# Attention scores written negated, with a running minimum in place of a maximum and its negation

### What does this kernel compute?

```python
s = jnp.einsum('bqhd,bqnhd->bhqn', q_r, k_r).astype(jnp.float32) * scale + bias[None]
p = jax.nn.softmax(s, axis=-1).astype(v.dtype)
return jnp.einsum('bhqn,bqnhd->bqhd', p, v_r)
```

### What does the change do?

The instruction that adds the bias now writes the sum negated and keeps a row minimum, which it writes where the negated maximum was. The second instruction, the wait ahead of it and its semaphore are gone, so ScalarE waits for the first one. The exponential reads its input with a factor of -1.

```diff
-        row_max = put("row_max", [P, P_SLOTS])
...
-        s_max = sem("s_max")
...
                 def exponent(j):
                     nk = TILES[j // 2][1] * P
-                    act.wait_ge(s_max, hp * 20 + (j + 1))
+                    act.wait_ge(s_added, hp * 20 + (j + 1))
                     u = j % P_SLOTS
-                    act.activation(p_sb[u][:, 0:nk], p_sb[u][:, 0:nk], ACT.Exp,
+                    act.activation(p_sb[u][:, 0:nk], p_sb[u][:, 0:nk], ACT.Exp, scale=-1.0,
                                    bias=neg_max[:, u:u + 1], accum_out=row_sum[:, u:u + 1])\
                        .then_inc(p_exp, 1)
...
                     dve.tensor_tensor_reduce(
                         out=p_sb[u][:, 0:nk], in0=bank(4 + j % 4, nk),
-                        in1=bias_of(j).rearrange("p r c -> p (r c)"), scale=1.0, scalar=-3.0e38,
-                        op0=ALU.add, op1=ALU.max, accum_out=row_max[:, u:u + 1]).then_inc(s_added, 1)
-                    dve.wait_ge(s_added, hp * 20 + (j + 1))
-                    dve.tensor_scalar(neg_max[:, u:u + 1], row_max[:, u:u + 1], -1.0, None, ALU.mult)\
-                       .then_inc(s_max, 1)
+                        in1=bias_of(j).rearrange("p r c -> p (r c)"), scale=-1.0, scalar=3.0e38,
+                        op0=ALU.add, op1=ALU.min, accum_out=neg_max[:, u:u + 1]).then_inc(s_added, 1)
```

### What does the profiler show before the change?

The page is one execution under the profiler, slowest core; times in us unless marked ns, Lnnn a source line. Parts: engine busy times, 40 slices in busy tenths (PEclk is TensorE's granted clock), DMA queues, the critical chain, the costliest instruction groups (busy, mean ns, idle before and its releaser), DMA issues.

```text
span 2562.7 us, 43088 instructions
## 1 busy us (share of the span) xinstructions
PE 2415.3 (94%) x17370; PEld 2074.8 (81%) x17370; DVE 1545.8 (60%) x2106; ACT 1256.9 (49%) x1794; POOL 400.9 (16%) x235
## 2 busy tenths in 40 slices
PE   7978998899999899199999999999999999999997
PEld 4666776677777687099999999999999999999996
DVE  3244324501101333678788888788888878887884
ACT  3024334400000211276677677677767767766773
POOL 1041221111121000302022102202201220220210
PEclk9989999899999999599999999999999999999999
DMA  8201110100101333378899789789889978988982
GB/s 192 41 25 38 37 22 6 41 25 25 49 25 33 142 140 136 110 250 269 281 300 299 264 297 317 267 288 333 274 278 309 296 264 299 316 275 282 318 273 77
DMA packets 348013, 481.40 MB, mean 188 GB/s; under 512 B 31634, under 2 KB 204329, under 8 KB 347856
## 3 DMA queue, kind: packets, MB, share of 16 engines
q1 hardware_dynamic: 340288, 453.74, 52.8%
q0 software_dynamic: 7568, 25.44, 4.8%
HBM read 453.78 MB, written 25.36 MB: 187 GB/s over the span
## 4 chain that ended last, share of the span: by engine, by line
PE 92%; DVE 4%; issue 1%; ACT 1%; DMA 0%; POOL 0%; SPq 0%; DVEq 0%; ACTq 0%; POOLq 0%
PE ps L1682 37%; PE ps L1399 27%; PE ps L1685 17%; PE ps L1605 4%; PE ps L1542 2%; PE ps L1672 1%; PE ps L1673 1%; DVE p_sb L1136 1%; PE ps L1497 1%; PE ps L1721 1%; PE ps L1534 1%; PE ps L1722 1%; DVE onaT L1148 1%; DVE top_i L1282 0%; DVE aff L1284 0%
## 5 line engine op out<-in xcount | busy, mean ns | idle before, releaser
L469 DVE TENSOR_TENSOR w_lo<-raw,w_hi 128x2048 bf16<-128x2048 f32 x380 | 868.1, 2287 | 181.7 <-ACT w_hi L920 181.4
L1682 PE MATMUL ps<-x_hl,w_hi 128*128 128x320 f32 x4096 | 728.1, 320 | 5.7 <-issue 5.7
L920 ACT ACTIVATE w_hi<-raw 128x2048 fp32r<-128x2048 f32 x384 | 731.7, 1906 | 0.0
L1682 PEld LDWEIGHTS ps<-x_hl,w_hi 128*128 128x128 f32 x4096 | 606.1, 189 | 6.2 <-issue 5.8
L1685 PE MATMUL ps<-x_b,w_lo 128*128 128x160 bf16 x4096 | 372.9, 234 | 0.0
L1682 PE MATMUL ps<-act_hl,w_hi 128*128 128x320 f32 x2048 | 350.8, 324 | 1.1 <-DVE act_hl L1345 1.1
L1682 PEld LDWEIGHTS ps<-act_hl,w_hi 128*128 128x128 f32 x2048 | 312.9, 195 | 3.2 <-DVE act_hl L1345 1.3
L1685 PEld LDWEIGHTS ps<-x_b,w_lo 128*128 128x128 bf16 x4096 | 271.3, 98 | 52.5 <-issue 0.2
L784 POOL DMA_INDIRECT y_out<-ye_p,idx_scatter x16 | 82.8, 5175 | 1113.6 <-DVE ye_s L1360 1045.9
L939 ACT ACTIVATE lows<-ps 128x320 f32<-128x320 f32 x256 | 112.0, 437 | 196.8 <-PE ps L1685 196.8
L893 ACT ACTIVATE sig<-ps 128x512 f32<-128x512 f32 (+1 forms) x48 | 25.3, 527 | 317.3 <-PE ps L1399 317.3
(11 more groups left out here) (200 smaller groups left out, 2626.4 us busy)
## 6 DMA issues: line engine op xcount, KB each, us to landing
raw<-in_w_g SPq DMA_DIRECT2D x64, 2048.0 KB, 9.8
raw<-in_w_u SPq DMA_DIRECT2D x64, 2048.0 KB, 9.8
raw<-in_w_d SPq DMA_DIRECT2D x64, 2048.0 KB, 11.5
m_raw<-in_w_in SPq DMA_DIRECT2D x16, 512.0 KB, 4.9
h_raw<-in_w_in SPq DMA_DIRECT2D x12, 512.0 KB, 4.2
x_in<-in_x SPq DMA_DIRECT2D x10, 512.0 KB, 4.6
x_res<-in_x SPq DMA_DIRECT2D x10, 512.0 KB, 4.0
y_out<-x SPq DMA_DIRECT2D x10, 512.0 KB, 2.9
```

The costliest lines, as they stand in the source:

```text
L469: engine.tensor_tensor(unit(w_lo, v), raw_half(v), unit(w_hi, v).bitcast(F32), ALU.subtract)\
L920: act.activation(unit(w_hi, w), raw_half(w), ACT.Copy).then_inc(hi_ready, 1)
L1682: pe.matmul(out, unit(w_hi, v)[:, k, cols], hl[:, k, :, :].rearrange("p a n -> p (a n)"), start=k == 0, stop=False)
```

### How fast was the old version?

| | |
|---|---|
| median of 3 runs | 2564.28 us (2563.73 to 2565.53) |
| the profiled execution | 2564.64 us, span 2562.7 us |
| TensorE (PE) busy | 2415.3 us, 94% |
| VectorE (DVE) busy | 1545.8 us, 60% |
| ScalarE (ACT) busy | 1256.9 us, 49% |
| GpSimd (POOL) busy | 400.9 us, 16% |
| chain that ended last | PE 92%, DVE 4%, issue 1%, ACT 1% |

### What happened to the run time?

The kernel needs nearly the same time, 0.31% less.

The median went from 2564.28 us to 2556.02 us (2552.00 to 2558.89, 7 runs; before in the same comparison 2560.74 to 2565.53). The ratio is 0.9969, with a 95% interval of 0.9957 to 0.9981: 8.3 us or 0.3% faster, where 2 us had been forecast. The profiled execution of after is its fastest one, 2552.0 us, with a span of 2550.1 us.

What follows compares the result with a forecast made beforehand. The prediction took a loop through both VectorE and TensorE as the bound. Four pass starts gaining 1.2 to 3.2 us gave 2564.3 - 2 = 2562.3 us; it predicted 2562.4 us, between 2560.0 and 2565.3 us.

Steps and rivals of the forecast that it cites:

- The place: Start of each of the four passes: only there the negation stands in the chain; a pass gains 0.3 to 0.8 us.
- The middle tiles: Steady part of a pass: without the negations VectorE's idle time grows and the period stays at 3.21 us.
- The reduction kept its duration: VectorE's reduction in each step: operands and shape stay, so it was expected to keep its 0.56 us.
- the exponential with its factor: The exponential gets a constant factor, which should cost nothing.
- The size: Gain at the pass starts: 0.3 to 0.8 us a pass, four passes 1.2 to 3.2 us.
- the gap around it: Negation at a pass start: 0.15 us itself, about 0.27 us together with the gap around it.
- the count: Negations in the chain at each pass start: two, at 223.78 and 226.22 us in the first, and perhaps one more.
- The chain of waits: Steady part: copy into onaT, normalisation, transposes, product with v, next copy, 3.21 us per tile; reduction and negation run beside it.

### Why was the prediction wrong?

**The main cause of the measured 8.3 us is a wait that VectorE had on itself.** The kernel before ran, in each step, a reduction, a wait for that reduction's own semaphore, and the negation. With the wait and the negation, reductions of 384 columns start 0.85 us apart; without them they start 0.47 us apart, and the four pass starts, where such steps stand one behind the other, became 8.0 us shorter. With the wait put back in the first six steps of each pass, and no negation at all, the kernel took 2562.69 us, as long as the kernel before (ratio 0.9996, 0.9986 to 1.0005); with the wait in all steps it took 2564.9 us. With an operation of the negation's size put back in all 80 steps, but no wait, it took 2554.49 us (ratio 0.9969), as fast as the changed kernel.

**The place was right: the start of the four passes.** The prediction said that the negation stands in the chain only there. With the maximum, wait and negation put back in the first six of a pass's 20 steps alone, the gain was gone (2561.66 us, ratio 1.000); with them put back in the other 14 alone, it stayed (2555.18 us, ratio 0.9969).

**The middle tiles were right.** It said that, past the start, the period of 3.21 us per tile of 128 queries stays and VectorE's idle time before its copy into onaT grows. The period stayed at 3.21 us, the idle time went from 0.28 to 0.87 us. The reduction kept its duration too (0.551 us after, 0.558 us before), and so did the exponential with its factor (0.61 us in both).

**The size was wrong, in two terms.** The prediction took 0.15 us for a negation, "with the gap around it about 0.27 us". A step got cheaper by 0.38 us (reductions of 384 columns 0.85 us apart before, 0.47 us after). The gap taken into account was that between operations that wait; it was not seen that, with no wait between them, two VectorE operations overlap, so that the next one starts 0.47 us after a reduction that is reported as 0.55 us. The other term was the count, two negations in the chain of a start and perhaps one more. At a start, four reductions stand one directly behind the other and two more after the first normalisations, and each pushes all that follows. Counted from the first reduction, the third normalisation started at 5.60 us before (226.48 - 220.88) and at 3.72 us after (224.89 - 221.17), 1.88 us earlier: four distances from one reduction to the next became shorter by 0.37 or 0.38 us, and two from a reduction to the normalisation behind it by 0.19 us. These last two are the ones that the prediction counted, and they were worth less than it said; the four that it left out make 1.5 us. Forecast were 0.3 to 0.8 us per start, 1.2 to 3.2 us in all; measured were 2.3 to 2.6 us in the first three starts and 0.8 us in the fourth, 8.0 us in all.

**The chain of waits misled.** Between the first and the fourth reduction it went to TensorE's scores ("221.37 1.65 PE") and showed the negation only behind the fourth. VectorE's timeline of the same stretch shows no idle time ahead of the second, third and fourth reduction. The scores were there: after the change the fourth reduction starts 2.13 us after TensorE's first score (222.34 - 220.21), before it started 3.26 us after it (223.18 - 219.92). VectorE's row of reduce, accumulator read, wait, negation set the pace.

**One term was missing: TensorE's clock.** Ahead of its first transposes of the first pass TensorE idled 1.45 us before and 0.51 us after the change. Before, its granted clock then fell to 0.50 (1.2 GHz) from 225.6 to 229.0 us, and likewise in the second and third start; after, it stayed at 1.00 (2.4 GHz) in these starts. With that idle time of the kernel before filled by four spare matmuls, the clock stayed at 1.00 in the first three starts too, the four starts became 1.4 us shorter, and the kernel took 2558.4 us (ratio 0.9978, 0.9968 to 0.9989). So of the 8.0 us that the starts lost with the change (37.39 to 29.39 us, summed over the four passes from the first reduction to the first copy into onaT), about 6.6 us are VectorE's own queue and 1.4 us go with the clock that its lateness had lowered. This is an estimate from one trace of each kernel; 0.2 of the 1.4 us belong to the fourth start, where the clock fell to 0.50 all the same. The Trainium skill, "TensorE: Matmul & The Clock Gate", section "HAM oscillation — how this bites in real kernels", describes a kernel whose matmuls run at 1.2 GHz after TensorE has waited for transfers. These rows show the same after a wait for VectorE, of 1.45 us.

**The fourth pass gained least,** 0.84 us and not 2.3 to 2.6 us. GpSimd works there at the same time, splitting weights. Two of VectorE's normalisations, 0.35 or 0.42 us else, took 2.04 and 1.92 us beside it before, and 2.32 us each after. From the timelines of before, GpSimd and then VectorE:

```profile
477.07 2.35 POOL L732 TENSOR_TENSOR w_low<-m_raw,w_high 128x1024 fp32r<-128x1024 f32 x1
```

```profile
477.52 2.04 DVE L1136 TENSOR_SCALAR p_sb<-p_sb,row_rec 128x256 f32<-128x256 f32 x1
```

From those of after:

```profile
470.26 2.34 POOL L730 TENSOR_TENSOR w_low<-m_raw,w_high 128x1024 fp32r<-128x1024 f32 x1
```

```profile
470.25 0.15 DVE L1129 RECIPROCAL row_rec<-row_sum 128x1 f32<-128x1 f32 x1
470.43 2.32 DVE L1131 TENSOR_SCALAR p_sb<-p_sb,row_rec 128x256 f32<-128x256 f32 x1
472.68 0.54 DVE L1121 CUSTOM_DVE_ANT_0 p_sb<-ps,bias_inner 128x384 f32<-128x384 f32 x1
```

The normalisation ends at 472.75 us, just behind GpSimd's operation (472.60 us). The Trainium skill, "SBUF — State Buffer", section "SBUF: two separate sides", says that GpSimd and those VectorE operations that run in a two-port mode or read two inputs from SBUF share one pair of ports as an exclusive lock, held for a whole instruction. The rows of the normalisation agree; in which mode it ran, no run shows. GpSimd's second such operation ended 8.96 us after the pass's first reduction before and 8.77 us after it now, so most of what the shorter steps would have given is lost in waiting for it. That is read from the two traces; no run took GpSimd's work away.

**What stays open.** The gain in the medians is 8.3 us and 7.0 us of it are seen at the end of the attention in the two traces; the rest is within the spread of the runs (3.5 us either way for the changed kernel). With the wait in every step and no negation, the middle tiles take 3.29 us and not 3.21 us. The traces show where: from the end of TensorE's product to VectorE's copy it is 0.21 us there (235.43 to 235.64) and 0.14 us in the kernel before (235.86 to 236.00). In that kernel VectorE's wait for itself and its wait for the product stand one directly behind the other, where the kernel before has the negation between them. Whether that is the cause was not tried.

### What carries over to other kernels?

When an operation is removed that had to wait for the one in front of it on the same engine, price the wait and not the operation: here the wait alone was worth 0.36 to 0.37 us per step at a pass start, the wait with its 0.15 us operation 0.37 to 0.38 us, and the operation alone 0.06 us. Look for such waits where a pipeline fills, and read the engine's own timeline there: rows without idle time that stand one behind the other all count, whatever engine the chain names. And see what the late engine does to TensorE's clock: here 1.45 us of idle time were followed by a stretch at 0.50.

### What did the runs show of the hardware that was not expected?

- Two VectorE operations with no wait between them overlap: reductions of 384 columns reported as 0.55 us start every 0.47 us, those of 256 columns reported as 0.42 us every 0.35 us, and a 128x1 operation reported as 0.15 us adds 0.06 us. A wait on the own semaphore in between makes it 0.84 and 0.71 us, with 0.28 us idle after the accumulator read. The Trainium skill, "VectorE: DVE Perf Modes", section "The DRAIN you can't avoid", reports chained copies that took as long with a semaphore after each as with one after the last. Here a semaphore that each reduction raises left the overlap as it is (the changed kernel), but VectorE's wait for it cost 0.36 to 0.37 us per step; for such a wait the measurement decides.
- Four matmuls of 64x384 in TensorE's idle time at the start of each pass (eight records, about 2.8 us) went with a granted clock of 1.00 in place of 0.95 in the whole stretch from 218 to 465 us, and made the kernel before 0.22% faster (0.11% to 0.32%).
